# A Conformer-style block on eight cores: ring positions kept across jobs, cast weights written back on landing, and casts moved to other steps

### What does this kernel compute?

```python
def reference(x, c, ...):              # x (8, 4096, 1024) f32, one layer
    mod = (silu(c) @ w_cond + b_cond)[:, None, :]
    sh1, sc1, gt1, sh2, sc2, gt2, sh3, sc3, gt3 = jnp.split(mod, 9, axis=-1)
    h = _rmsnorm(x, norm_pre[0]) * (1 + sc1) + sh1
    y = _swiglu(h, ffn_w_in[0], ffn_w_out[0])          # 1024 -> 2 x 2816 -> 1024
    x = x + 0.5 * gt1 * _rmsnorm(y, norm_post[0])
    h = _rmsnorm(x, norm_pre[1]) * (1 + sc2) + sh2
    y = _token_mixer(h, w_mix_in, w_mix_out, ...)      # 1024 -> 2816, window attention and
    x = x + gt2 * _rmsnorm(y, norm_post[1])            # gated recurrence, 1024 -> 1024
    h = _rmsnorm(x, norm_pre[2]) * (1 + sc3) + sh3
    y = _swiglu(h, ffn_w_in[1], ffn_w_out[1])
    return x + 0.5 * gt3 * _rmsnorm(y, norm_post[2])
```

### What was edited?

The ring's count runs on from job 0 into job 1, and starts job 2 at slot 2, instead of starting each of them at slot 0. In job 0 a chunk is written back two chunks earlier in SyncE's program during the gate phase, one earlier during the output phase. The eight mixer casts have a semaphore each, stand at other steps, in another order (the last two in jobs 2 and 3), and the key weights' cast leaves out the unused half; the loads of the first mixer weights are spread over job 2's chunks 14, 17 and 20 (before: 20, 21, 21). The 17 casts of the second FFN lie in jobs 3 to 5 (6, 6, 5) instead of jobs 2 to 5 (3, 5, 5, 4).

```diff
--- before.py
+++ after.py
@@ -125,8 +125,9 @@
 DVE_G = {66: 0, 67: 1}
 FSQ = {47: 0, 48: 1, 53: 2, 54: 3}
 
-MIX_CASTS = (2, 6, 10, 14, 18, 30, 36, 42)
-CASTS = {2: (14, 24, 29), 3: (4, 11, 18, 25, 30), 4: (4, 11, 18, 25, 30), 5: (4, 11, 18, 25)}
+
+MIX_CASTS = {(1, 1): "F", (1, 5): "V", (1, 9): "G", (1, 13): "Q", (1, 17): "Y", (1, 32): "K", (2, 25): "O0", (3, 2): "O1"}
+CASTS = {3: (6, 11, 16, 21, 26, 31), 4: (3, 9, 15, 21, 27, 31), 5: (4, 10, 16, 22, 28)}
 WHEN = {}
 for _at, _tab in (("pe", PE_AT), ("act", ACT_AT), ("dve", DVE_AT)):
     for _name, (_first, _dist) in _tab.items():
@@ -222,7 +223,8 @@
 
         d_ccol, d_ident, d_cols, d_rope_in, d_mix_in = (sem("ld_ccol"), sem("ld_ident"), sem("ld_cols"), sem("ld_rope"), sem("ld_mix"))
         d_brow, d_npo, d_ropest = sem("ld_brow"), sem("ld_npo"), sem("st_rope")
-        d_wm, d_wf1 = sem("cast_wm"), sem("cast_wf1")
+        d_wf1 = sem("cast_wf1")
+        d_wm = {g: sem("cast_wm" + g) for g in MG}
         d_fw = [Land(sem("fw%d" % i)) for i in range(6)]
         d_fp = [Land(sem("fp%d" % i)) for i in range(6)]
         d_wb = [Land(sem("wb%d" % i)) for i in range(6)]
@@ -380,7 +382,7 @@
         for j in range(NJ):
             for c in range(NCHUNK):
                 if j < MIX_END:
-                    slot = ("fw", (c if j == 0 else p) % (6 if j < 2 else 5))
+                    slot = ("fw", p % (6 if j < 2 else 5))
                     FW[j, c] = (fw[slot[1]],) + (d_fp if j == 0 else d_fw)[slot[1]].next()
                 else:
                     slot = ("fwe", p % 12)
@@ -388,7 +390,10 @@
                 PREV[j, c] = in_slot.get(slot)
                 in_slot[slot] = (j, c)
                 p += 1
-            if j in (0, 1, MIX_END - 1):
+
+            if j == 1:
+                p = 2
+            elif j == MIX_END - 1:
                 p = 0
         FOLLOWS = {was: now for now, was in PREV.items() if was is not None}
 
@@ -1563,7 +1568,8 @@
 
             def cast_mixer(g):
 
-                G_.dma_start(out=wm_s[g], in_=wm_d[g]).then_inc(d_wm, 16)
+                n = 8 * MGW[g]
+                G_.dma_start(out=wm_s[MG[g], :, 0:n], in_=wm_d[MG[g], :, 0:n]).then_inc(d_wm[g], 16)
 
             def cast_second():
 
@@ -1581,9 +1587,9 @@
                     roots(j, 2 * f + 1)
                     if j == 0 and f + 6 < NCHUNK:
                         cast(f + 6)
-                    if j == 1 and f in MIX_CASTS:
+                    if (j, f) in MIX_CASTS:
                         G_.wait_ge(s_gate, GI[j, f, i])
-                        cast_mixer(MIX_CASTS.index(f))
+                        cast_mixer(MIX_CASTS[j, f])
                     if f in CASTS.get(j, ()):
                         G_.wait_ge(s_gate, GI[j, f, 0])
                         cast_second()
@@ -1606,12 +1612,12 @@
                     elif ci == 5 and nn == 1:
                         for tt in range(4):
                             out_root(j, i, tt)
-                    if j == 1 and NF + s in MIX_CASTS:
+                    if (j, NF + s) in MIX_CASTS:
                         if i == 0:
                             G_.wait_ge(s_chunk, CI[j, nn, ci - 1])
                         else:
                             G_.wait_ge(s_out, OI[j, nn, 0, 3])
-                        cast_mixer(MIX_CASTS.index(NF + s))
+                        cast_mixer(MIX_CASTS[j, NF + s])
                     if NF + s in CASTS.get(j, ()):
                         free, value = released(j, NF + s)
                         G_.wait_ge(free, value)
@@ -1679,13 +1685,19 @@
                     SP.wait_ge(d_wf1, 16 * 17)
                 SP.dma_start(out=t[:, 0:width(c)], in_=wf_s[JOBS[j][0], c, :, 0:width(c)]).then_inc(land, 16)
 
+            def store_w(c):
+
+                SP.wait_ge(FW[0, c][1], FW[0, c][2])
+                SP.dma_start(out=wf_s[0, c, :, 0:width(c)], in_=FW[0, c][0][:, 0:width(c)]).then_inc(WB[c][0], 16)
+
             def load_mw(m, name):
                 t, land, _ = MW[m, name]
                 n = 8 * MGW[name]
+                if m == 0:
+                    SP.wait_ge(d_wm[name], 16)
                 if name == "F" and m:
                     SP.wait_ge(s_py, 4 * m)
                 elif name == "F":
-                    SP.wait_ge(d_wm, 16 * 8)
                     SP.wait_ge(s_acc, 16 * 9)
                 elif name in ("V", "G") and m:
                     SP.wait_ge(s_yo, 4 * m)
@@ -1745,8 +1757,8 @@
                     if i != NBK[j] - 1:
                         continue
                     if j == 0:
-                        SP.wait_ge(FW[0, f][1], FW[0, f][2])
-                        SP.dma_start(out=wf_s[0, f], in_=FW[0, f][0][:]).then_inc(WB[f][0], 16)
+                        for c in ((0, 1, 2) if f == 0 else (f + 2,)):
+                            store_w(c)
                         if f == 5:
                             for _ in range(4):
                                 load_mod(*pieces[loaded[0]])
@@ -1772,11 +1784,10 @@
                         load_mres(m, f - 19)
                     if m is not None and f == 17:
                         load_mw(m, "O1")
-                    if mn is not None and f == 20:
+                    if mn == 0 and f in (14, 17, 20):
+                        load_mw(0, {14: "F", 17: "V", 20: "G"}[f])
+                    elif mn is not None and f == 20:
                         load_mw(mn, "F")
-                    if mn == 0 and f == 21:
-                        load_mw(0, "V")
-                        load_mw(0, "G")
                 for s, (n, i, ci) in enumerate(STEPS[j]):
                     k = s // NBK[j]
                     if s and not (j == LAST and n == 1):
@@ -1788,8 +1799,8 @@
                         load_w(*FOLLOWS[was])
                     if j == 0 and i == 0:
                         c = NF + 6 * n + ci
-                        SP.wait_ge(FW[0, c][1], FW[0, c][2])
-                        SP.dma_start(out=wf_s[0, c, :, 0:width(c)], in_=FW[0, c][0][:, 0:width(c)]).then_inc(WB[c][0], 16)
+                        if NF < c < NCHUNK - 1:
+                            store_w(c + 1)
                     mods(j, "o", s)
                     if s % NBK[j]:
                         continue
```

### What does the profiler show before the change?

How to read it: one execution, slowest core, us unless ns; L and a number is a source line. 1 busy time by engine, 2 the same in 40 slices (tenths; PEclk the granted TensorE clock), 3 DMA queues, 4 the chain that set the end, 5 groups by cost and what they waited for, 6 DMA issues and landing times.

```text
span 2551.8 us, 41509 instructions; the slowest of 8 cores (2524.7 to 2551.8 us)
## 1 busy us (share of the span) xinstructions
PE 2426.5 (95%) x13057; PEld 1162.8 (46%) x13314; DVE 1387.6 (54%) x2534; ACT 926.1 (36%) x1649; POOL 205.4 (8%) x292
## 2 busy tenths in 40 slices
PE   3998999998799999999999999999999999999998
PEld 2443444444344444544444444444444444444444
DVE  5563346535248548458468377287386385443343
ACT  2221221122244444444544544445444443322211
POOL 1000100000000100100100100100100100000000
PEclk7999999999999999999999999999999999999999
DMA  9898959879877797797766566655655655866653
GB/s 268 208 227 219 244 147 229 218 172 284 233 224 205 219 265 211 223 255 212 233 234 211 191 228 195 220 199 185 230 190 199 209 180 172 281 208 196 219 186 128
DMA packets 136209, 545.72 MB, mean 214 GB/s; under 512 B 16416, under 2 KB 18720, under 8 KB 123424
## 3 DMA queue, kind: packets, MB, share of 16 engines
q1 hardware_dynamic: 129328, 499.45, 60.0%
q0 software_dynamic: 6096, 43.52, 11.7%
q10 hardware_dynamic: 576, 0.09, 0.0%
HBM read 517.83 MB, written 94.90 MB: 240 GB/s over the span
## 4 chain that ended last, share of the span: by engine, by line
PE 83%; DMA 7%; DVE 4%; issue 3%; ACT 1%; SPq 1%; DVEq 0%; ACTq 0%; POOL 0%; POOLq 0%
PE psum_all L517 22%; PE psum_all L531 21%; PE psum_all L555 18%; PE psum_all L681 4%; PE psum_all L577 4%; PE psum_all L584 4%; DMA fw<-wf_s 3%; PE psum_all L593 2%; PE psum_all L472 2%; PE psum_all L595 1%; DVE Sf L1221 1%; DMA xin<-x1s 1%; DMA stg<-w_cond 1%; PE psum_all L569 1%; PE psum_all L616 1%
## 5 line engine op out<-in xcount | busy, mean ns | idle before, releaser
L517 PE MATMUL psum_all<-hF,fw 128*128 128x512 bf16 x2240 | 543.3, 383 | 35.7 <-DMA fw<-wf_s 19.1
L555 PE MATMUL psum_all<-fw,act 128*128 128x512 bf16 x2252 | 530.4, 381 | 26.9 <-DMA fw<-wf_s 9.8
L531 PE MATMUL psum_all<-hF,fw 128*128 128x512 bf16 x2234 | 539.5, 382 | 3.7 <-issue 1.3
L863 ACT ACTIVATE tg<-psum_all 128x512 f32<-128x512 f32 x352 | 209.6, 596 | 730.3 <-PE psum_all L517 704.0
L1106 DVE SCALAR_TENSOR_TENSOR tg<-tg,psum_all 128x512 f32<-128x512 f32 x352 | 240.6, 684 | 297.2 <-ACT tg L863 295.5
L517 PEld LDWEIGHTS psum_all<-hF,fw 128*128 128x128 bf16 x2288 | 219.2, 98 | 293.6 <-issue 52.8
L555 PEld LDWEIGHTS psum_all<-fw,act 128*128 128x128 bf16 x2288 | 219.7, 98 | 288.0 <-issue 44.5
L531 PEld LDWEIGHTS psum_all<-hF,fw 128*128 128x128 bf16 x2288 | 219.3, 98 | 257.8 <-issue 14.4
L1112 DVE SCALAR_TENSOR_TENSOR act<-tg,psum_all 128x512 bf16<-128x512 f32 x352 | 241.0, 685 | 73.9 <-PE psum_all L531 67.4
L1121 DVE TENSOR_TENSOR ob<-psum_all,G 128x512 f32<-128x512 f32 x112 | 74.3, 685 | 122.0 <-ACT tg L870 121.2
L846 ACT ACTIVATE xn<-xin 128x1024 bf16<-128x1024 f32 x92 | 96.4, 1050 | 88.4 <-DMA xin<-x 45.1
(11 more groups left out here) (154 smaller groups left out, 2369.3 us busy)
## 6 DMA issues: line engine op xcount, KB each, us to landing
fw<-wf_s SPq DMA_DIRECT2D x320, 512.0 KB, 6.0
mw<-wm_s SPq DMA_DIRECT2D x56, 1024.0 KB, 8.0
fwe<-wf_s SPq DMA_DIRECT2D x96, 512.0 KB, 4.3
stg<-w_cond SPq DMA_DIRECT2D x36, 1024.0 KB, 11.7
xre<-x SPq DMA_DIRECT2D x36, 512.0 KB, 9.6
wf_s<-w_ffn POOLq DMA_DIRECT2D x17, 1024.0 KB, 12.4
xin<-x2s SPq DMA_DIRECT2D x34, 512.0 KB, 5.5
fw<-w_ffn POOLq DMA_DIRECT2D x32, 512.0 KB, 11.4
```

Source lines behind the costliest of these rows:

```text
L517: mt = P.matmul(bank(b), lhsT=w3[:, kk, 0:128], rhs=h[:, kk, :], start=(kk == 0), stop=(kk == 7))
L531: mt = P.matmul(bank(b + 1), lhsT=w3[:, kk, 128:256], rhs=h[:, kk, :], start=(kk == 0), stop=(kk == 7))
L555: mt = P.matmul(bank(tt), lhsT=acts[i][:, f, tt * 128:(tt + 1) * 128], rhs=wt[:, (f - f0) * 512:(f - f0 + 1) * 512], start=(f == 0), stop= ...
L863: A.activation(out=tg[(gi - 1) % 2][:], in_=bank(2 * (p % 2)), func=AF.Tanh, scale=0.5).then_inc(s_tanh, 1)
```

### How long did it take before?

| | before |
|---|---|
| time, median of 3 runs | 2596.45 us (2557.36 to 2799.4) |
| profiled execution | 2552.87 us |
| its span, slowest core (core 2) | 2551.8 us (cores 2524.7 to 2551.8) |
| PE / DVE / ACT / POOL busy | 95% / 54% / 36% / 8% |
| chain that ended last | PE 83%, DMA 7%, DVE 4%, issue 3% |
| queue of SyncE, 499.45 MB | 60.0% of 16 DMA engines |
| queue of GpSimd (casts), 43.52 MB | 11.7% |

### What happened to the run time?

The kernel now needs 0.57% less time.

| | before | after |
|---|---|---|
| time, median of 10 runs each | 2559.36 us | 2546.34 us |
| ratio | | 0.9943, 95% interval 0.9921 to 0.9966 |
| spans of the eight cores, profiled | 2524.7 to 2551.8 us | 2510.0 to 2548.5 us |

(Some executions of both kernels are disturbed, all cores of a die then being slower; the ratio leaves them out.)

What follows compares the result with a forecast made beforehand. TensorE, busy 95% of the span, was taken as the bound. Gains of 7 + 5 + 7 + 9 + 7 = 35 us less 7 left about 28 of 2552.87 us: predicted 2526 us, range 2506 to 2562.

Steps and rivals of the forecast that it cites:

- The waits to be won: TensorE standing still for weight chunks, all in the first 700 us: 36.8 us, 19.1 + 9.8 + 7.9.
- The ring count and the early write-backs: Job 0 and the changes to jobs 1 and 2: chunks stored or loaded sooner, winning 7, 5 and 7 us.
- slow matmuls after a pause: After four pauses the first eight matmuls, 3.57 us instead of 1.73, speed up: about 2 us each, 7 in all.
- The casts taken out of job 2: Job 2's remaining 13 us of waits (3.4 and 9.8) fall with three casts and mixer loads moved or spread: 9 us.
- The price in jobs 3 to 5: One cast more in each of jobs 3 to 5, DMA engines 84% busy, little TensorE slack: 7 us allowed.
- the strongest way to the other side: Denser casts of jobs 3 to 5 starve the five-buffer ring, 10 us per job plus gate: about 2570 us; slower 0.06.

### Why was the prediction half wrong?

**The main cause of the measured 0.6%.** The change wins about 26 us on the slowest core up to late in job 2 (read at the load of a rope table that each job with a next mixer issues at the same step; this is the mark below), and gives 20 of them back in jobs 3 and 4, because the weight casts it put there hold up loads on which TensorE waits a little later: its waits in these two jobs grew from 6.4 to 24.8 us. Shown by undoing parts: with jobs 3 to 5 given their old casts and the left-over ones moved into job 1, the two jobs fell from 398.6 to 373.9 us, TensorE's waits in them to 1.7 us, and the whole to 0.9891 of the time before (0.9799 to 0.9983; medians 2530.82 and 2552.83 us).

**The waits to be won: right.** The forecast put them at 36.8 us of standing still for weight chunks before 700 us. After the change the slowest core has 4.7 us of them left.

**The ring count and the early write-backs: right in mechanism for two of three places.** They were counted as 7 us in job 0, 5 at its change to job 1 and 7 at the change to job 2, and some of the 7 us that slow matmuls after a pause were to give back. Without the moved casts they brought the slowest core 12.3 us forward by the mark late in job 2, and the kernel to 0.9915 of its time (0.9878 to 0.9953), some 22 us. The waits in job 0 and at the change to job 1 went from the slowest core. Of the 8.1 us at the change to job 2, 4.7 stayed; with the casts moved and the ring as before, no core waited there. So the casts' old steps had a part in that wait, which the forecast had given to the ring count alone.

**The casts taken out of job 2: right up to job 2, less one wait that came into view.** Forecast 9 us and a share of the 7; without the ring's part the moved casts brought the slowest core 14.1 us forward by the same mark. The two parts add up to 12.3 + 14.1 = 26.4 us, and 26.2 were measured with both, where the forecast's gains were 35. That the sum fits so closely is partly luck, since both parts work on the same wait at the change to job 2. Part of what is missing from the 35 us is in job 2: the wait of 9.8 us for a chunk is gone, but shortly behind its place TensorE now stands 6.9 us for an output that waits for an activation load of 17.39 us. That load took no less before (19.5 to 20.2 us); by the traces the longer wait had hidden it, which was not tried apart.

**The price in jobs 3 to 5: the step that failed.** The prediction allowed 7 us for one more cast in each of those jobs, with the DMA engines at 84%. Measured: 20 us in jobs 3 and 4 alone, so that the casts' part by itself turned from a win into 1.0017 (0.9997 to 1.0036). The mean DMA share is not the way to price a cast: over the same work, from mark to mark, it is 0.80 before and after in job 3, and 0.82 and 0.86 in job 4. What counts is which load each cast meets. Two were read from the trace after. The last mixer cast stood 4.5 us behind an activation load, which then took 20.36 us; ScalarE waited 14.7 us for it, VectorE's queue behind it was late with the attention's output, and TensorE stood 11.0 us. (That is a core that ends after its neighbour; on the four that end before theirs the same cast did no such harm.) A second-FFN cast at step 27 of job 4 stood 3.0 us ahead of two mixer-weight loads; TensorE stood 8.2 us. Moving that one cast two steps earlier, to where the kernel before had one, on top of the move of the mixer cast, took these waits away on every core: job 4 of the slowest core fell to 188.7 us, from 199.4 with the mixer cast alone moved and 196.9 with neither.

**What the strongest way to the other side got right.** It named the denser casts of jobs 3 to 5, but starving the weight ring. In the profile after, TensorE waited for the ring 4.7 us in the whole span, 4.3 of them in job 1; it was the loads with no ring behind them, activations and the mixer's weights, that came late.

**What the first explanation missed.** The 11.0 us wait looked like the main loss, but with the last mixer cast moved away it went and the kernel stayed at 0.9948 (0.9922 to 0.9974): the slowest core's two jobs took 398.7 us, as in the changed kernel, with waits of 4.7 us for a chunk, 3.6 for the attention's output and 7.6 for mixer weights. In these stretches several loads were short of slack, and taking away the longest wait let the next one through. Left open: whether job 3's remaining loss (196.7 us on the slowest core with both of these casts moved, 190.7 to 192.0 on the other cores that end after their neighbours, 188 with the old casts) comes from the sixth cast or from the steps of the others; that was not tried apart.

### What carries over to other kernels?

Price a moved transfer by the loads that it will stand beside, not by the mean busy share: list the loads of the stretch that feed the bottleneck, and keep the cast clear of them. (Here a cast 3.0 us ahead of its loads and one 4.5 us behind its load did harm, on the later core of each pair above all; with the first moved to 21 us ahead the two loads landed in 8.5 and 12.1 us.) A mark that every stage has (here a small load issued at one step of each job) shows in three rows where a change wins and where it loses, which the list of waits alone did not. With several parts in one change, run each alone: here one was worth 0.9915 and the other 1.0017, and the sum hid both.

### What was not expected of the hardware?

Cores go in pairs. In the profiled execution after, in each of the pairs 0 and 1, 2 and 3, 4 and 5, 6 and 7 one core is 17 to 25 us longer than the other, though all run the same program on data of one size:

```profile
core 0: 2535.0 us, clock 0.991
core 1: 2510.0 us, clock 0.992
core 2: 2524.2 us, clock 0.994
core 3: 2548.5 us, clock 0.984
```

The lag is not made by the change, which only widens it: in the profiled execution before it is 12 to 14 us in every pair. Which core of a pair ends later differs from execution to execution. The collisions hit the later core: cores 0, 3, 5 and 7 waited 9.5 to 11.0 us for the attention's output near 730 us, cores 1, 2, 4 and 6 did not, with the same cast 4.5 us behind the same load. So the metric, the slowest core, always sees the worse of each pair. The Trainium skill, "HBM Reference", section on the specifications of TRN2, says that the two cores of an HBM domain share its bandwidth. Neighbours that disturb each other would fit that, but no run here shows which cores share, or takes one core of a pair away to show that this sharing is the cause. That wait took both, the later place in the pair and the core's own cast beside the load; the wait for mixer weights late in job 4 reached one leading core too (4.1 us on core 4). With the old casts in jobs 3 to 5 the lag was 12 to 14 us again, and the slowest core needed 373.9 us for the two jobs, about what the leading one (core 1) took in the changed kernel, 372.7.
